# Stacking the high and low parts of attention on TensorE's partitions, and reordering the work at several joints of a fused two-layer kernel

## The diff under test

- Queries: `QC[g]` holds, for key head g, the high part on that head's 64 partitions and the low part on the other 64. Keys: `KC[g]` holds the high part on both halves, so one product of 128 rows gives high x high + low x high. A second product of 64 rows adds high x low. The four products of 128 rows of a unit come first, then the four of 64 rows.
- Values: `VC` holds the 64 high columns and the 64 low columns of a key head side by side, so one product gives both in two halves of the PSUM partitions; VectorE adds the second half in one more pass (`rest`).
- ScalarE makes the high part of each query tile and of the keys in two passes of 64 partitions; VectorE makes the low parts so too, with a copy of the keys to the other half.
- The order of work is changed at the first tiles (`x_square`, `x_low`), the gate product (`gl`), the split of `wo` weights (after `sb` 4 and 5, not 2 and 3) and the load of the last one, the first block's feed-forward (`hidden_stage`, `hidden_sum`), its end (`x2_square`, `last_join`, `x2_rstd`), and the last merge (`high_m`, `low_m`).

```diff
     _order.remove(("wo", _i))
-    _order.insert(_order.index(("sb", 2 + _i)) + 1, ("wo", _i))
+    _order.insert(_order.index(("sb", 4 + _i)) + 1, ("wo", _i))
...
 for _m in range(MT):
-    RSTD_ORDER += [("fo", _m)] + ([("x2", _m - 1)] if 0 < _m < 4 else []) + ([("x2", _m)] if _m > 2 else [])
+    RSTD_ORDER += [("fo", _m)] + ([("x2", _m - 1)] if _m % 4 else []) + ([("x2", _m)] if _m % 4 == 3 else [])
...
         pre1, xn_a, junk_a = at("pre1", [P, D], 132.5), at("xn_a", [P, 2, D], 136.5), at("junk_a", [P, D], 144.5)
-        QH, QL = at("QH", [P, 4, SEQ], 100.5, f32r), at("QL", [P, 4, SEQ], 116.5, f32r)
-        KH, KL = at("KH", [P, SEQ], 132.5, f32r), at("KL", [P, SEQ], 136.5, f32r)
-        VH, VL = at("VH", [P, MT, P], 140.5, f32r), at("VL", [P, MT, P], 144.5, f32r)
+        QC = [at("Q20", [P, 4, SEQ], 100.5, f32r), at("Q21", [P, 4, SEQ], 116.5, f32r)]
+        KC = [at("K20", [P, SEQ], 132.5, f32r), at("K21", [P, SEQ], 136.5, f32r)]
+        KL = at("KL", [P, SEQ], 202.5, f32r)
+        VC = at("VC", [P, MT, KV, 2, HD], 140.5, f32r)
...
         xt_hi, rel_set = sem("xt_hi"), sem("rel_set")
-        q_hi, k_hi, v_hi = sem("q_hi"), sem("k_hi"), sem("v_hi")
+        q_hi, k_hi, v_hi, q_lo = sem("q_hi"), sem("k_hi"), sem("v_hi"), sem("q_lo")
...
                 merge_load(f)
-            panel(("wo", 2), wo1[:, :, 512:768])
+            for i in range(2, 4):
+                panel(("wo", i), wo1[:, :, 256 * i:256 * (i + 1)])
             sp.wait_ge(ml_ready, 5)
             sp.dma_start(post1[:], bass.AP(io["norm_mix_post"].tensor, 0, [[0, P], [1, D]])).then_inc(rows1_in, 16)
             sp.dma_start(pre2[:], bass.AP(io["norm_mlp_pre"].tensor, 0, [[0, P], [1, D]])).then_inc(rows1_in, 16)
             for m in range(2):
                 sp.dma_start(xr1[m][:], xv[:, m, :]).then_inc(xr1_in[m], 16)
-            for i in range(3, 4):
-                panel(("wo", i), wo1[:, :, 256 * i:256 * (i + 1)])
...
             x_high(0)
-            x_square(4)
             x_high(1)
             x_high(2)
             hi(("q", 0))
             x_high(3)
+            x_square(4)
+            hi(("q", 1))
             x_square(5)
-            hi(("q", 1))
...
                 filled(act, ("q", t))
-                A(QH[:, t, :], psum(("q", t)), ACT.Copy).then_inc(q_hi, 1)
+                for g in range(KV):
+                    hp = slice(g * HD, (g + 1) * HD)
+                    A(QC[g][hp, t, :], psum(("q", t))[hp], ACT.Copy).then_inc(q_hi, 1)
...
             filled(act, ("kv", 0))
-            A(KH[:], psum(("kv", 0)), ACT.Copy).then_inc(k_hi, 1)
+            for g in range(KV):
+                hp = slice(g * HD, (g + 1) * HD)
+                A(KC[g][hp], psum(("kv", 0))[hp], ACT.Copy).then_inc(k_hi, 1)
...
             filled(act, ("vt", 0))
-            A(VH[:], psum(("vt", 0)).rearrange("p (m n) -> p m n", m=MT), ACT.Copy).then_inc(v_hi, 1)
+            A(VC[:, :, :, 0, :], psum(("vt", 0)).rearrange("p (m g d) -> p m g d", m=MT, g=KV), ACT.Copy).then_inc(v_hi, 1)
...
                 hp = slice(g * HD, (g + 1) * HD)
-                A(AOH[hp, :, n * P:(n + 1) * P], psum(("o", u))[hp].rearrange("p (j t) -> p j t", j=4), ACT.Copy
+                A(AOH[hp, :, n * P:(n + 1) * P], psum(("o", u))[0:HD].rearrange("p (j t) -> p j t", j=4), ACT.Copy
...
             gelu(1)
+            hi(("gl", 0))
+            hi(("gl", 1))
             gelu(2)
-            hi(("gl", 0))
             gelu(3)
             attn_store(6)
-            hi(("gl", 1))
...
                     hi(("sb", f + 2))
-                if f < 2:
-                    hi(("wo", f))
+                if f in (2, 3):
+                    hi(("wo", f - 2))
                 if f == 7:
                     filled(act, ("sb", 7))
                     hi(("wo", 2))
+                    hi(("wo", 3))
                 act.wait_ge(m_sum, f + 1)
                 A(XBH[:, :, f, :], wide(gs[f % 5][:]), ACT.Copy).then_inc(mh_ready, 1)
-            hi(("wo", 3))
...
             sum_high(0, 3)
+            hidden_stage(2)
             seven_hi(0, 2)
-            hidden_stage(2)
+            hidden_stage(3)
             seven_hi(0, 3)
-            hidden_stage(3)
...
             f_square(4)
+            f_square(5)
             x2_square(4)
-            f_square(5)
+            f_square(6)
             x2_square(5)
-            f_square(6)
-            x2_square(6)
             f_square(7)
             t2_high(4)
+            x2_square(6)
...
                         A((AVH, BVH)[f // 4][:, f % 4, :], (avec, bvec)[f // 4][:, f % 4, :], ACT.Copy).then_inc(branch_hi, 1)
-                    if s == "b":
-                        high_m(f)
+                    if s == "b" and f:
+                        high_m(f - 1)
+            high_m(7)
...
                 x_norm(m)
-            for m in range(3):
-                x_low(m)
+            x_low(0)
+            x_low(1)
             lo(("q", 0))
+            x_low(2)
...
             def q_low(t):
-                dve.wait_ge(q_hi, t + 1)
-                TT(QL[:, t, :], psum(("q", t)), QH[:, t, :].bitcast(f32), ALU.subtract).then_inc(evicted[BUF["q", t]], 1)
+                for g in range(KV):
+                    hp, other = slice(g * HD, (g + 1) * HD), slice((1 - g) * HD, (2 - g) * HD)
+                    dve.wait_ge(q_hi, 2 * t + g + 1)
+                    TT(QC[g][other, t, :], psum(("q", t))[hp], QC[g][hp, t, :].bitcast(f32), ALU.subtract
+                       ).then_inc(*((evicted[BUF["q", t]], 1) if g else (q_lo, 1)))
...
             lo(("u", 0))
-            dve.wait_ge(k_hi, 1)
-            TT(KL[:], psum(("kv", 0)), KH[:].bitcast(f32), ALU.subtract).then_inc(evicted["A0"], 1)
+            for g in range(KV):
+                hp, other = slice(g * HD, (g + 1) * HD), slice((1 - g) * HD, (2 - g) * HD)
+                dve.wait_ge(k_hi, g + 1)
+                nc.vector.tensor_copy(KC[g][other], KC[g][hp].bitcast(f32)).then_inc(q_lo, 1)
+                TT(KL[hp], psum(("kv", 0))[hp], KC[g][hp].bitcast(f32), ALU.subtract
+                   ).then_inc(*((evicted["A0"], 1) if g else (q_lo, 1)))
             lo(("u", 1))
             lo(("u", 2))
             dve.wait_ge(v_hi, 1)
-            TT(VL[:], psum(("vt", 0)).rearrange("p (m n) -> p m n", m=MT), VH[:].bitcast(f32), ALU.subtract
-               ).then_inc(evicted["X0"], 1)
+            TT(VC[:, :, :, 1, :], psum(("vt", 0)).rearrange("p (m g d) -> p m g d", m=MT, g=KV),
+               VC[:, :, :, 0, :].bitcast(f32), ALU.subtract).then_inc(evicted["X0"], 1)
...
                 hp, sl = slice(g * HD, (g + 1) * HD), slice(n * P, (n + 1) * P)
-                TT(AOL[hp, :, sl], psum(("o", u))[hp].rearrange("p (j t) -> p j t", j=4), AOH[hp, :, sl].bitcast(f32),
-                   ALU.subtract).then_inc(evicted[BUF["o", u]], 1)
+                rest = AOL[hp, :, sl].bitcast(f32)
+                link(TT(AOL[hp, :, sl], psum(("o", u))[0:HD].rearrange("p (j t) -> p j t", j=4), AOH[hp, :, sl].bitcast(f32), ALU.subtract))
+                TT(AOL[hp, :, sl], psum(("o", u))[HD:P].rearrange("p (j t) -> p j t", j=4), rest, ALU.add
+                   ).then_inc(evicted[BUF["o", u]], 1)
...
             z_low(1)
-            z_low(2)
             lo(("gl", 0))
             gate_attn(6)
+            lo(("gl", 1))
+            z_low(2)
             z_low(3)
-            lo(("gl", 1))
...
                     lo(("sb", f + 2))
-                if f < 2:
-                    lo(("wo", f))
+                if f in (2, 3):
+                    lo(("wo", f - 2))
...
             sum_low(1, 2)
-            seven_lo(0, 2)
-            sum_low(2, 3)
-            seven_sums(0, (2, 3))
-            seven_lo(0, 3)
             for n in range(4):
                 hidden_sum(0, n)
+            seven_lo(0, 2)
+            seven_sums(0, (2, 3))
+            sum_low(2, 3)
+            seven_lo(0, 3)
...
             last_join(0)
+            last_join(1)
             f_scale(4)
-            last_join(1)
+            last_join(2)
+            f_scale(5)
             x2_norm(4)
-            f_scale(5)
-            last_join(2)
+            last_join(3)
             x2_norm(5)
             f_scale(6)
-            last_join(3)
-            x2_norm(6)
             t2_low(4)
             f_scale(7)
+            x2_norm(6)
...
                 TT(G, psum(key), G, ALU.mult).then_inc(evicted[BUF[key]], 1)
+                if s == "b" and 0 < f < 5:
+                    low_m(f - 1)
...
                     TT(M[:, f, :], M[:, f, :], G, ALU.add).then_inc(m_added_d, 1)
-                else:
-                    low_m(f)
...
                 for j in range(4):
-                    for a, b in ((QH, KH), (QH, KL), (QL, KH)):
-                        last = mm(psum(("s", u))[:, j * 256 + lo_:(j + 1) * 256], a[hp, j, tq], b[hp, tk],
-                                  start=(a is QH and b is KH), stop=(a is QL))
```

(16 more changed lines are left out.)

## What the kernel has to compute

```python
def sliding_window_attention(q, k, v, sinks, rel_bias):
    ...
    logits = jnp.einsum('bnqkgd,bnskd->bnkgqs', qb, kb, preferred_element_type=jnp.float32) * (HEAD_DIM ** -0.5)
    ...
    logits = jnp.where(mask[None, :, None, None], logits + bias[None, None], NEG_INF)
    m = jnp.maximum(jnp.max(logits, axis=-1, keepdims=True), s)
    p = jnp.exp(logits - m)
    denom = jnp.sum(p, axis=-1, keepdims=True) + jnp.exp(s - m)
    probs = (p / denom).astype(v.dtype)
    out = jnp.einsum('bnkgqs,bnskd->bnqkgd', probs, vb)
    return out.reshape(B, L, ATTN_WIDTH)

def first_block(x, ...):
        h = rmsnorm(x, norm_mix_pre[l])
        q, k, v, u, g_attn, g_ssm = jnp.split(h @ w_in[l], SPLITS, axis=-1)
        y_attn = sliding_window_attention(q, k, v, sinks[l], rel_bias) @ w_attn_branch[l]
        z = jax.nn.gelu(s5_ssm(u, ...))
        z = z * jax.nn.sigmoid(z @ w_glu[l])
        y_ssm = z @ w_ssm_branch[l]
        merged = jax.nn.sigmoid(g_attn) * y_attn + jax.nn.sigmoid(g_ssm) * y_ssm
        x = x + rmsnorm(merged @ w_out[l], norm_mix_post[l])
        h = rmsnorm(x, norm_mlp_pre[l])
        f = jnp.square(jax.nn.relu(h @ w_ff_in[l])) @ w_ff_out[l]
        x = x + rmsnorm(f, norm_mlp_post[l])
...
# second block: three gated branches a, b, c, merged and added
    merged = (jax.nn.sigmoid(g_a) * y_a + jax.nn.sigmoid(g_b) * y_b + jax.nn.sigmoid(g_c) * y_c)
    return x + merged @ w_o
```

## The kernel as it stood

| | before |
|---|---|
| time, median of 3 runs | 2119.12 us (2118.62 to 2120.51) |
| profiled execution | 2119.76 us, its span 2118.0 us |
| PE busy | 2069.0 us, 98% of the span, 9636 matmuls |
| VectorE (DVE) busy | 1218.2 us, 58% |
| ScalarE (ACT) busy | 789.5 us, 37% |
| GpSimd (POOL) busy | 273.3 us, 13% |
| chain that ended last | PE 88%, issue 4%, DVE 4%, ACT 2%, DMA 1%, POOL 1% |

### One profiled run, no edit

One profiled execution on the slowest core, in us unless ns is written; L12 is line 12 of the kernel. 1 busy time (PEld: TensorE's weight loads), 2 busy tenths in 40 slices (PEclk: granted clock), 3 DMA queues, 4 the chain that ended last, 5 costly groups with the idle time before them and its releaser, 6 DMA issues.

```text
span 2118.0 us, 24265 instructions
## 1 busy us (share of the span) xinstructions
PE 2069.0 (98%) x9636; PEld 1711.5 (81%) x9636; DVE 1218.2 (58%) x1322; ACT 789.5 (37%) x1116; POOL 273.3 (13%) x507
## 2 busy tenths in 40 slices
PE   7999999998999999999999999999999999999998
PEld 5888888876787888888888887888888888878787
DVE  4226566745548777764566765674454656535552
ACT  4146666243333444433433444134444333222221
POOL 1377196000110000000000310200000000000100
PEclk9999999999999999999999999999999999999999
DMA  6533232675521544468665734023332212333413
GB/s 155 122 90 115 96 114 90 157 248 191 177 90 45 164 152 141 149 223 309 235 222 197 264 124 132 4 80 109 111 115 104 80 60 80 134 145 113 169 60 110
DMA packets 201302, 290.01 MB, mean 137 GB/s; under 512 B 27588, under 2 KB 130661, under 8 KB 200933
## 3 DMA queue, kind: packets, MB, share of 16 engines
q1 hardware_dynamic: 191712, 265.78, 37.7%
q10 hardware_dynamic: 9476, 22.67, 3.3%
HBM read 210.17 MB, written 77.07 MB: 136 GB/s over the span
## 4 chain that ended last, share of the span: by engine, by line
PE 88%; issue 4%; DVE 4%; ACT 2%; DMA 1%; POOL 1%; SPq 0%; ACTq 0%; DVEq 0%; POOLq 0%
PE A L2419 8%; PE A L2421 8%; PE A L2420 8%; PE X L2755 5%; PE X L2756 5%; PE X L2757 5%; PE A L2755 4%; PE A L2757 4%; PE A L2756 4%; PE X L2778 2%; PE X L2775 2%; PE X L2777 2%; PE A L2681 2%; PE A L2683 2%; PE A L2682 2%
## 5 line engine op out<-in xcount | busy, mean ns | idle before, releaser
L1616 DVE TENSOR_TENSOR WL<-raw,WH 128x1024 fp32r<-128x1024 f32 (+1 forms) x110 | 115.6, 1052 | 284.4 <-ACT WH L1058 284.3
L1058 ACT ACTIVATE WH<-raw 128x1024 fp32r<-128x1024 f32 (+1 forms) x110 | 97.3, 886 | 310.9 <-PE A L2421 172.5
L2419 PE MATMUL A<-XH,WH 128*128 128x512 f32 x384 | 151.7, 395 | 0.0
L2421 PE MATMUL A<-XH,WL 128*128 128x512 f32 x384 | 149.7, 390 | 0.0
L2420 PE MATMUL A<-XL,WH 128*128 128x512 f32 x384 | 149.5, 389 | 0.0
L1630 DVE TENSOR_TENSOR WL<-S,WH 128x512 fp32r<-128x512 f32 x128 | 88.2, 690 | 101.0 <-ACT WH L1083 99.6
L1083 ACT ACTIVATE WH<-S 128x512 fp32r<-128x512 f32 x128 | 80.3, 628 | 117.5 <-PE X L2757 51.4
L1630 DVE TENSOR_TENSOR WL<-raw,WH 128x512 fp32r<-128x512 f32 x96 | 66.0, 688 | 93.8 <-ACT WH L1083 93.7
L2064 DVE TENSOR_TENSOR H2L<-ring,H2H 128x2048 fp32r<-128x2048 f32 x25 | 57.3, 2291 | 97.6 <-ACT H2H L1410 97.6
L2755 PE MATMUL X<-TH,WH 128*128 128x512 f32 x280 | 108.9, 389 | 0.0
L2756 PE MATMUL X<-TL,WH 128*128 128x512 f32 x280 | 108.9, 389 | 0.0
(11 more groups left out here) (573 smaller groups left out, 5545.8 us busy)
## 6 DMA issues: line engine op xcount, KB each, us to landing
raw<-in_w_in SPq DMA_DIRECT2D x49, 1024.0 KB, 5.3
ring<-a_scr SPq DMA_DIRECT2D x26, 1024.0 KB, 9.2
ring<-in_w_ff_out SPq DMA_DIRECT2D x26, 1024.0 KB, 7.6
raw<-in_w_ff_in SPq DMA_DIRECT2D x16, 1024.0 KB, 7.9
a_scr<-SB SPq DMA_DIRECT2D x16, 1024.0 KB, 6.4
g_scr<-stage SPq DMA_DIRECT2D x24, 512.0 KB, 3.6
g_scr<-gst ACTq DMA_DIRECT2D x32, 256.0 KB, 2.8
x_scr<-xr ACTq DMA_DIRECT2D x16, 512.0 KB, 2.8
```

The source lines that it names most:

```text
L1058: A(unit_home(WH[:, r % 2, 0:kb, :], key), unit_of(raw[:, SLOT[p], 0:kb, :], key, i), ACT.Copy).then_inc(w_hi, 1)
L1616: TT(unit_home(WL[:, r, 0:kb, :], key), unit_of(raw[:, SLOT[p], 0:kb, :], key, i), unit_home(WH[:, r, 0:kb, :], key).bitcast(f32), ALU.sub ...
L2419: mm(dst, WH[:, r, k, :], xh, start=(k == 0), stop=False)
L2421: return mm(dst, WL[:, r, k, :], xh, start=False, stop=(k == kb - 1))
```

## A guess before measuring

The prediction took TensorE to bound the kernel through attention. About 16 us there, 11 us of waits, 3 us of clock and 3 us at other joints made 33 us saved: 2086 us, range 2074 to 2101.

## On the chip

The edit saved 1.4% of the run time.

| | before | after |
|---|---|---|
| time, median | 2119.82 us (2118.62 to 2122.95) | 2089.84 us (2088.19 to 2093.77) |
| ratio, 95% interval | 1 | 0.9859 (0.9841 to 0.9877) |
| profiled execution, span | 2119.76 us, 2118.0 us | 2093.77 us, 2092.0 us |

The account below looks back on a forecast made before the run.

Parts of the forecast that it names:

- TensorE's work in attention: In each attention unit of 14.99 us, four fewer score products save 0.54 us and two fewer value products 0.45 us.
- All of it on the path, and the added pass free: In attention, about 16 us over 16 units all shorten the kernel; VectorE's second subtraction pass per unit fits its idle time.
- The two large joints: At the state space gate product and branch projection, 11 of 13.9 us of TensorE waits saved, plus 3 us of clock.
- The small joints: At the first tiles, feed-forward end and last merge, about 3 us saved together.
- The way to the slower side: Added passes delay weight splits before attention, reordered queues open waits over 40 us: about 2126 us; slower given 0.02.

## Afterwards

### Why the total was right and several of its terms were not

The main cause of the 30 us is the new order of work at the joints between stages: with it alone the kernel took 2095.43 us against 2120.71, 25.3 us less; with the stacked attention alone 2114.75 us, 6.0 us less. The prediction gave 16 us to attention and 17 to the joints, in sum 33 us. Attention came out some 10 us under its share and the joints some 8 us over theirs, so the total came out right by luck: two errors cancelled.

- **TensorE's work in attention: right.** The forecast was 0.54 us of score products and 0.45 us of value products per unit (one block of 128 tokens of one key head). A unit went from 14.99 to 14.06 us where nothing else held it, 0.93 us: 0.49 us in the transposes and scores (2.60 to 2.11 us by their starts) and 0.45 us in the values. The four score products removed were sized about right, but only because the change puts those of one depth together: with depths alternating a unit took 15.21 us, longer than before, as each change between products of 128 and of 64 rows costs 0.195 us.
- **All of it on the path, and the added pass free: wrong, the failed step.** The prediction held that TensorE's whole saving shortens the kernel, as VectorE's second subtraction pass per unit fits in its idle time: VectorE was busy for 134.82 of 210 us, and that share was read as room. But its idle time lies inside a round that it closes with ScalarE: scores, maximum, exponentials on ScalarE, table load, weight split, subtraction, and again. At rest this round was shorter than TensorE's unit by an amount that the share doesn't show. The change took 0.93 us off the unit and put 0.69 us on the round. While GpSimd works (72.90 of the 80 us from 265 to 345 us), the round also has two weight splits of 1413 instead of 1225 ns, a scaling of 1388 instead of 1224, and two tiny passes of 570 and 660 instead of 162 and 154: 1.45 us. The kernel before bore nearly as much of this without a wait of TensorE; with the change the round wins, and TensorE waits, in units of up to 15.1 us. Without the second pass TensorE was busy for 79.56 of these 80 us instead of 76.94, and the kernel took 2084.53 us, 5.3 us less; with GpSimd held back, the added pass in place, all units there took 14.03 to 14.07 us. What attention gained alone, 6.0 us, is what remains of 16 x 0.93 = 14.9 us. Of the 9 us lost some 5.4 went into longer units; with the stacked attention alone, 0.7 us were lost ahead of attention, and 2.8 us between its end and the gate product, where TensorE waited 1.4 instead of 0.2 us for the last subtraction and 6.6 instead of 5.2 us ahead of the gate product.
- **The two large joints: the total somewhat too large, the waits the oversized term.** For the gate product and the branch and output projections the prediction counted 11 us of shorter waits and 3 us of clock, 14 us. Measured were 11.2 us (25.3 of all joints less 14.1 of the small ones), 11.7 by the starts of the stages. The waits did not vanish: with the joints alone those at these places fell from 15.8 to 8.0 us. The one before the gate product went from 5.2 to 1.3 us there, and to 2.9 us in the profiled execution of the changed kernel; TensorE still stops for 3.0 us and for 1.8 us (3.5 us with the joints alone), now later in the branch projection, each time for a split of branch weights that comes behind a split of output weights in VectorE's queue. The other 3 to 4 us fit the clock: the mean granted clock rose from 0.94 to 0.98 around the branch projection with the joints alone (to 0.96 in the changed kernel), and from 0.93 to 1.00 from 450 to 476 us. No run varies the clock by itself, so this split is an estimate.
- **The small joints: wrong, mis-sized.** The prediction put the first tiles, the feed-forward part with its end, and the last merge at 3 us together and gave no sum for it; with their old order put back the changed kernel took 2103.93 us, 14 us more. TensorE's waits in these places made 14.1 us in the kernel before and 5.3 us with the joints alone. Most of the rest fits the clock: soon after 3.04 us of idle time in the last merge the granted clock was 0.50, 1.2 GHz, for some 3 us, and over the 90 to 95 us around there and around the end of the feed-forward part its mean rose from 0.98 to 1.00, some 3.7 us by estimate.
- **The way to the slower side did not come.** The prediction named added passes that delay the weight splits before attention, and new waits of over 40 us at the reordered queues. (It counted three more passes for the keys on each engine; the diff gives VectorE three and ScalarE one.) New waits came, but in attention, and its longer units took back some 5 us.

On VectorE and GpSimd the Trainium skill, page "SBUF — State Buffer", section "Who interferes with whom", says that a VectorE instruction with two SBUF inputs contends with a GpSimd instruction that reads SBUF, and one with at most one SBUF input, outside the 2-port perf modes, does not. The traces agree: the split of weights, with both inputs in SBUF, 1225 ns with GpSimd at rest and 1413 ns with it at work; the subtraction from PSUM 1225 ns both times (the low part of the turned probabilities, one input in PSUM).

On the change of depth the Trainium skill, page "TensorEngine Tiling (Array Packing)", section "Key Properties", says that changing the tiling mode drains TensorE. The run with alternating depths fits that, at 0.195 us a change; that products of 64 rows count as another mode, and that the drain is what takes the time, no run here shows.

### What to carry to other kernels

Before work is put on an engine with idle time, follow the round that its instructions close with the other engines and compare its length with the period of the bound engine, in the stretch where a third engine disturbs it most; a busy share of two thirds can be a closed round. When a change reorders many joints, add up every wait of the bound engine in the places that it touches, and the slow clock after the long ones, before putting down a round number for "the others". When products of different depths share a unit, group them by depth.

### What the runs showed of the hardware beyond the forecast

A change of depth between neighbouring products, 128 rows to 64 or back, cost 0.195 us, more than a whole score product (0.12 us). And the passes that GpSimd's work hurts most in proportion are the smallest: 128 x 4 numbers went from 162 and 154 ns to 570 and 660 ns, nearly as much lost per unit (0.91 us) as the whole change took off TensorE's unit.
